# Index keys and head weights in one transfer, four row tiles asked for at once, in the front of a decoder layer

## What was changed

The index key weights (64 columns, loaded twice into the two halves of `Wik`) and the head weights (`Wiw`, 16 columns) become one tile `Wkw` of 144 columns: one load fills columns 64 to 143, and VectorE copies columns 64 to 127 to 0 to 63. Row tiles 0 to 3 are asked for without a wait, with two more staging buffers in the space of `acc[1]`; the gain row is asked for behind row tile 0. The query weights are asked for once the gains and row tile 1 have landed, not after the transposes of row tile 0. In group b = 0 the head weights are computed sooner, and both last key projections ahead of the queries.

```diff
-        Wik, Wiw = sb("Wik", [128, KC, 128], BF16, es), sb("Wiw", [128, KC, 16], BF16, es)
+        Wkw = sb("Wkw", [128, KC, 144], BF16, es)
...
-        x_in = [sem(f"f_x_in{i}") for i in range(2)]
+        x_in = [sem(f"f_x_in{i}") for i in range(4)]
+        xst += [acc[1][:, D * i:D * i + D] for i in range(2)]
...
-                l = [[("T", 0, 0)], [("T", 0, 1), ("N", 2, 0)], [("T", 1, 0)], [("T", 1, 1), ("N", 3, 0)], [("K", 0, 0), ("S", 2, 0)], [("K", 1, 0)],
-                     [("T", 2, 0)], [("T", 2, 1), ("S", 3, 0), ("N", 4, 0)], [("W", 0, 0)], [("T", 3, 0)], [("T", 3, 1), ("S", 4, 0), ("N", 5, 0)],
-                     [("I", 0, q) for q in range(4)], [("K", 2, 0)], [("I", 0, q) for q in range(4, 8)], [("K", 3, 0)]]
+                l = [[("T", 0, 0)], [("T", 0, 1), ("N", 2, 0)], [("T", 1, 0), ("S", 2, 0)], [("T", 1, 1), ("N", 3, 0)], [("W", 0, 0)], [("K", 0, 0)],
+                     [("T", 2, 0), ("S", 3, 0)], [("T", 2, 1), ("N", 4, 0)], [("K", 1, 0)], [("T", 3, 0)], [("T", 3, 1), ("S", 4, 0), ("N", 5, 0)],
+                     [("K", 2, 0)], [("K", 3, 0)], [("I", 0, q) for q in range(4)], [("I", 0, q) for q in range(4, 8)]]
...
         def run_pool():
-            for half in range(2):
-                wload(Wik[:, :, half * 64:(half + 1) * 64], w_in, C_IK, 64, ik_in)
-            wload(Wiw[:, :, :], w_in, C_IW, 16, iw_in)
+            wload(Wkw[:, :, 64:144], w_in, C_IK, 80, kw_in)
             pool.dma_start(out=kbias_b[:, :], in_=keybias[0:1, :].partition_broadcast(128), max_dma_last_dim=4096).then_inc(kb_in, 16)
-            pool.wait_ge(tp_pe, TPOS["T", 0, 1] + 1)
+            pool.wait_ge(g_in, 16)
+            pool.wait_ge(x_in[1], 16)
             wload(Wiq[0], w_in, C_IQ, 512, iq_in[0])
             wload(Wiq[1], w_in, C_IQ + 512, 512, iq_in[1])
...
+        def xslot(s):
+            return s if s < 4 else s % 2
...
-                    if s >= 2:
+                    if s == 4 or s == 5:
+                        sp.wait_ge(nst, s - 3)
+                    elif s >= 6:
                         sp.wait_ge(nst, s - 1)
-                    sp.dma_start(out=xst[s % 2], in_=xs[tile_of[s] * 128:(tile_of[s] + 1) * 128, :]).then_inc(x_in[s % 2], 16)
-                if s == 1:
+                    sp.dma_start(out=xst[xslot(s)], in_=xs[tile_of[s] * 128:(tile_of[s] + 1) * 128, :]).then_inc(x_in[xslot(s)], 16)
+                if s == 0:
                     brow(gain_b, norm_mix[0:1, :], g_in)
...
             dve_scale(0)
+            dve.wait_ge(kw_in, 16)
+            dve.tensor_copy(out=Wkw[:, :, 0:64], in_=Wkw[:, :, 64:128]).then_inc(fills, 1)
             dve_scale(1)
```

More of the change, by code:

```diff
@@ L378, in stage_front @@
         nss, nrs = ([sb(f"{n}{i}", [128, 1], F32, es) for i in range(2)] for n in ("nss", "nrs"))
-        ik_in, iw_in, iq_in, mask_out = wsem("f_ik_in"), wsem("f_iw_in"), [wsem(f"f_iq_in{i}") for i in range(2)], wsem("f_mask_out")
+        kw_in, iq_in, mask_out = wsem("f_kw_in"), [wsem(f"f_iq_in{i}") for i in range(2)], wsem("f_mask_out")
         g_in, kb_in, fills = sem("f_gains_in"), wsem("f_kbias_in"), sem("f_fills")
-        x_in = [sem(f"f_x_in{i}") for i in range(2)]
+        x_in = [sem(f"f_x_in{i}") for i in range(4)]
+        xst += [acc[1][:, D * i:D * i + D] for i in range(2)]
         xr_out = [sem(f"f_xr_out{i}") for i in range(4)]
@@ L518, in pe_task @@
                 if j == 0:
-                    pe.wait_ge(ik_in, 32)
+                    pe.wait_ge(kw_in, 16)
+                    pe.wait_ge(fills, 5)
                 pe.wait_ge(tp_dve, TPOS["T", j, 1] + 1)
-                proj(PJ[:, 0:128], lambda c: Wik[:, c, :], lambda c: xr[:, j % 4, c, :]).then_inc(pj_pe, 1)
+                proj(PJ[:, 0:128], lambda c: Wkw[:, c, 0:128], lambda c: xr[:, j % 4, c, :]).then_inc(pj_pe, 1)
                 return
@@ L525, in pe_task @@
                 if j == 0:
-                    pe.wait_ge(iw_in, 16)
-                proj(PJ[:, 0:16], lambda c: xr[:, 0, c, :], lambda c: Wiw[:, c, :]).then_inc(pj_pe, 1)
+                    pe.wait_ge(kw_in, 16)
+                proj(PJ[:, 0:16], lambda c: xr[:, 0, c, :], lambda c: Wkw[:, c, 128:144]).then_inc(pj_pe, 1)
             else:
@@ L576, in act_norm @@
         def act_norm(s):
-            act.wait_ge(x_in[s % 2], 16 * (s // 2 + 1))
+            act.wait_ge(x_in[xslot(s)], 16 if s < 4 else 16 * (s // 2))
             if s >= 2:
@@ L580, in act_norm @@
                 act.wait_ge(nrt, 2 * (s - 1))
-            act.activation(out=xn[s % 2], in_=xst[s % 2], func=AF.Square, scale=float(D ** -0.5),
+            act.activation(out=xn[s % 2], in_=xst[xslot(s)], func=AF.Square, scale=float(D ** -0.5),
                            accum_out=nss[s % 2][:, 0:1]).then_inc(nsq, 1)
@@ L627, in dve_scale @@
             dve.wait_ge(nrt, 2 * s + 2)
-            dve.scalar_tensor_tensor(out=xn[s % 2], in0=xst[s % 2], scalar=nrs[s % 2][:, 0:1], in1=gain_b,
+            dve.scalar_tensor_tensor(out=xn[s % 2], in0=xst[xslot(s)], scalar=nrs[s % 2][:, 0:1], in1=gain_b,
                                      op0=ALU.mult, op1=ALU.mult).then_inc(nst, 1)
```

## What the kernel has to compute

```python
D_MODEL, SEQ, IDX_HEADS, IDX_DIM, DSA_TOPK = 2048, 4096, 16, 64, 256
def hybrid_mixer(xn, w_in, lb, ...):          # xn = rms_norm(x, norm_mix)
    proj = xn @ w_in
    (hq, hf, hi, hg, aq, ak, av, iq, ik, iw) = jnp.split(proj, SPLIT_POINTS, axis=-1)
    ...
def dsa_group(q, k, v, q_idx, k_idx, w_idx, ...):
    w_idx = w_idx.astype(f32) * (IDX_HEADS ** -0.5 * IDX_DIM ** -0.5)
    ...
        logits = jnp.einsum('bthd,bsd->bths', qib, k_idx)
        idx_score = jnp.einsum('bth,bths->bts', wb, jax.nn.relu(logits))
        _, sel = lax.top_k(idx_score, top)
```

## The kernel as it stood

| what | us |
|---|---|
| median of 3 runs (3204.31 to 3632.03) | 3208.97 |
| the profiled execution, its own time | 3200.09 |
| its span, slowest core | 3198.5 |
| spans of all 8 cores | 3169.2 to 3198.5 |

### Its profile

The page is one execution under the profiler, slowest core; times in us unless marked ns, Lnnn a source line. Parts: engine busy times, 40 slices in busy tenths (PEclk is TensorE's granted clock), DMA queues, the critical chain, the costliest instruction groups (busy, mean ns, idle before and its releaser), DMA issues.

```text
span 3198.5 us, 54336 instructions; the slowest of 8 cores (3169.2 to 3198.5 us)
## 1 busy us (share of the span) xinstructions
PE 2826.2 (88%) x18232; PEld 1494.0 (47%) x18232; DVE 1556.6 (49%) x2804; ACT 1311.6 (41%) x2943; POOL 334.5 (10%) x349
## 2 busy tenths in 40 slices
PE   2666777879999999789999999897799999999999
PEld 1444433335555555446565656443444444444444
DVE  2467788527756776334333333234523525343345
ACT  2456767844444444345555555215522121111110
POOL 2211111002222222100000000000000000000000
PEclk7789999989999999899999999999999999999999
DMA  9334221363128312376536442663256363544543
GB/s 186 120 99 110 76 80 53 93 125 95 57 95 136 86 57 76 99 154 142 135 89 146 133 136 97 192 115 66 35 80 97 53 104 55 88 71 77 82 68 117
DMA packets 185818, 318.04 MB, mean 99 GB/s; under 512 B 29648, under 2 KB 130896, under 8 KB 178128
## 3 DMA queue, kind: packets, MB, share of 16 engines
q0 software_dynamic: 123904, 118.14, 26.1%
q1 hardware_dynamic: 61648, 196.43, 18.3%
HBM read 396.50 MB, written 36.18 MB: 135 GB/s over the span
## 4 chain that ended last, share of the span: by engine, by line
PE 68%; ACT 10%; DVE 9%; issue 5%; DMA 5%; POOLq 1%; SPq 0%; ACTq 0%; DVEq 0%; another core or an unknown queue 0%
PE ps L222 45%; PE ps L1312 13%; DMA Wh<-w_in 3%; PE fr_lg L545 2%; DVE A L1076 2%; DVE Wh L293 2%; PE fr_sm L557 2%; ACT R L621 2%; PE ps L1376 2%; PE ps L1363 2%; DVE X L628 1%; ACT X L581 1%; POOLq L99 1%; DMA gxk_b<-xkn 1%; DMA X<-xnTs 1%
## 5 line engine op out<-in xcount | busy, mean ns | idle before, releaser
L222 PE MATMUL ps<-Wh,Wh 128*128 128x512 bf16 x3584 | 780.3, 380 | 4.0 <-ACT Wh L1899 1.8
L222 PEld LDWEIGHTS ps<-Wh,Wh 128*128 128x128 bf16 x3584 | 350.9, 98 | 427.4 <-issue 8.6
L1312 PE MATMUL ps<-Wh,X 128*128 128x512 bf16 x2016 | 473.7, 380 | 29.2 <-DVE knp L1478 18.8
L2091 DVE TENSOR_TENSOR X<-ps,X 128x512 f32<-128x512 f32 x256 | 176.7, 691 | 474.5 <-PE ps L222 445.1
L222 PE MATMUL ps<-Wh,X 128*128 128x512 bf16 (+1 forms) x1824 | 360.5, 351 | 27.7 <-POOLq L99 15.6
L1939 ACT ACTIVATE hx<-ps 128x512 f32<-128x512 f32 x128 | 76.4, 597 | 690.3 <-PE ps L222 690.3
L621 ACT ACTIVATE R<-fr_lg,absw 128x1024 bf16<-128x1024 f32 (+1 forms) x320 | 308.4, 1031 | 54.6 <-PE fr_lg L545 52.3
L222 PE MATMUL ps<-X,Wh 128*128 128x128 bf16 (+1 forms) x2048 | 291.0, 299 | 18.6 <-ACT kk L933 18.6
L1523 DVE TENSOR_TENSOR ptm<-ptb,maskT 128x512 bf16<-128x512 bf16 x288 | 122.1, 425 | 351.6 <-ACT ptb L1450 342.0
L1312 PEld LDWEIGHTS ps<-Wh,X 128*128 128x128 bf16 x2016 | 187.2, 98 | 219.6 <-issue 36.9
L222 PEld LDWEIGHTS ps<-Wh,X 128*128 128x128 bf16 x1824 | 175.9, 98 | 177.5 <-issue 30.5
(11 more groups left out here) (226 smaller groups left out, 3113.2 us busy)
## 6 DMA issues: line engine op xcount, KB each, us to landing
X<-xnTs SPq DMA_DIRECT2D x48, 2048.0 KB, 9.2
xst<-xs SPq DMA_DIRECT2D x32, 1024.0 KB, 6.1
Wh<-w_down POOLq DMA_DIRECT2D x64, 512.0 KB, 11.6
Wh<-w_in POOLq DMA_DIRECT2D x8, 2048.0 KB, 24.9
xnTs<-xr SPq DMA_DIRECT2D x32, 512.0 KB, 6.8
Wh<-w_up POOLq DMA_DIRECT2D x8, 2048.0 KB, 25.4
Wu<-w_up POOLq DMA_DIRECT2D x8, 2048.0 KB, 25.0
Wh<-w_in POOLq DMA_DIRECT2D x12, 1024.0 KB, 23.8
```

Of the source, the lines that this page charges most:

```text
L222: i = pe.matmul(ps, lhs(c), rhs(c), start=(c == 0), stop=(c == n - 1))
L1312: m = pe.matmul(bank(G)[:, :], x[:, G % 4, c, :], w[:, c, :], start=(c == 0), stop=(c == KC - 1))
L2091: dve.tensor_tensor(out=hres[qt][:, n * 512:(n + 1) * 512], in0=ps[3 + d % 3][:, :], in1=hres[qt][:, n * 512:(n + 1) * 512], op=ALU.add).t ...
```

## Measured

Run time stayed within half a per cent, down by 0.29%.

| | before | after |
|---|---|---|
| median, us | 3207.8 | 3202.7 |
| ratio, 95% interval | | 0.9971 [0.9963, 0.9979] |
| profiled execution, its own time | 3200.09 | 3198.76 |
| its span, slowest core | 3198.5 | 3197.2 |
| spans of its cores, mean | 3185.7 | 3186.1 |

What follows compares the result with a forecast made beforehand. The prediction took waits on DMA before the first index logits (89.98 us) as the bound on what the change touches; 14 us from packets plus 2 from the key projection, 16 of 3209 us, gave 3193 us, between 3181 and 3207.

Steps and rivals of the forecast that it cites:

- The DMA queue is full, so asking sooner mostly reorders, and fewer packets save: Before the first index logits: DMA engines are full, so sooner requests mostly reorder the queue and only fewer packets save time.
- the DMA engines' busy share of 0.32 in 69 to 83 us: Late in the wait for the query weights: a share still 0.32, given as a sign that the DMA engines are full.
- 4096 small packets, at up to 78 ns each, are 10 to 20 us, likeliest 14: Casting queue, first 90 us: one 80-column load removes 4096 packets; 20 us at the 78 ns mean, estimated 10 to 20.
- The last key projection moves ahead into the wait, about 1.7 us: Between last query projection and first logit: the key projection, about 1.7 us with copy and hand-overs, moves into the wait.
- from the logits on the order of work is unchanged: From the first index logits to the end: the order of work stays the same, so the shift was expected to carry.
- The copy and its wait on VectorE are hidden: VectorE, front stage: the new copy of key columns and its wait fall while the query weights are still under way.
- The shift carries to the end: From the logits to the kernel's end: the saving of 14 + 2 = 16 us of 3209 was expected to remain.

## Looking back

### Why the prediction was right in direction and too large in size

The measured ratio, 0.9971 [0.9963, 0.9979], is a gain of 9.3 us (6.7 to 11.9) where 16 us were predicted; the median after, 3202.7 us, lies in the predicted range of 3181 to 3207 us, and the change stayed within 2%. Its terms did not come out that way: 14 us were put on the packets and 2 on the key projection, and the traces have 3.2 and 1.7 us, with another 2.9 us from an effect that was not foreseen. That the sum still lies in the range is in part luck.

**Main cause.** In the first 85 us each core waits for the query weights, of which the second half lands last. The change brings that landing sooner by loading key and head weights in one transfer, and it shortens the way from there to the last index logit by putting the last two key projections ahead of the query projections. Over eight kernels with the parts put in and taken out, the second half of the query projection started at 74.8 us as a mean with the merged load (five kernels, 74.0 to 75.6) and at 78.0 us without it (three, 76.6 to 79.0): 3.2 us. From there to the first logit it took 8.4 us with a key projection last and 6.7 us with both ahead: 1.7 us. From the first logit to the last it took 571.4 against 568.5 us: 2.9 us. The sum is 7.8 us, and 4.6 of them, the larger part, come from the order. The two traces show 6.3 us at the last logit, and the repeated runs 9.3 us. The whole times fit the sum but do not price its parts: with the three loads put back alone the gain was gone (ratio 1.0003 [0.9991, 1.0015]), the merged load alone gave 1.0001 [0.9988, 1.0015], and the order of the key projections alone 0.9979 [0.9954, 1.0003].

**"The DMA queue is full, so asking sooner mostly reorders, and fewer packets save."** Held in its conclusion. The query weights were asked for 5.4 us sooner, yet with the old three loads and the sooner requests the second half started at 78.5 us, against 76.6 before and 79.0 with only the key order changed. With the merged load it started at 74.0 to 75.0 us with the sooner requests and at 74.7 and 75.6 without them. But the queue was not full to its end: the DMA engines' busy share of 0.32 in 69 to 83 us, which the prediction took for a sign of it, means that two thirds of the engines' time were free while the second half was still under way.

**"4096 small packets, at up to 78 ns each, are 10 to 20 us, likeliest 14."** This is the step that failed, a term mis-sized: the packets taken away were worth 3.2 us at the landing of the second half. First, their price. The casting queue (the weights' transfers) lost 4128 packets, and its share of 90 us fell from 52.4% to 44.6% as a mean of the cores, 7.0 us of all 16 engines: 7.0 x 16 / 4128 is 27 ns a packet. With the merged load put alone into the kernel before it was 9.2 points, 32 ns. The packet records of the two traces say the same directly: before, 4096 packets of 128 B took 33 ns each and 2144 of 64 B or less took 25 ns, after, 2048 packets of 160 B took 38 ns, and the 4224 packets of about 1 KB, nearly all of them query weights, took 134 and 133 ns and three quarters of the queue's time before. The mean of 78 ns was made by these. A line through 128 B and 1 KB, an estimate of 18 ns and 0.11 ns a byte, gives 37 ns at 160 B, where 38 were measured. The Trainium skill, page "DMA: Bandwidth & Descriptors", section "Why small descriptors are slow (HBM only)", describes a small fixed overhead per packet on top of its bytes. The 25 to 38 ns for up to 160 B against 134 ns for 1 KB agree with a price that has a part of each kind. Second, the prediction let every us of engine time that was freed come back at the landing, and of these 7 to 8 us only 3.2 did. Two rows show that the two are not the same: in 15 to 22 us the share before was 1.45, so packet times overlap and add up to more than the time that passed, and in the last 4 us before the second half landed it was 0.16 on the slowest core of either kernel, so the end was not set by what all 16 engines can carry. How the rest divides between the two was not settled.

**"The last key projection moves ahead into the wait, about 1.7 us."** Held: 1.7 us. But the order was worth another 2.9 us that the prediction missed when it said "from the logits on the order of work is unchanged". The order was unchanged and TensorE's granted clock was not: 24 to 32 us behind the first logit it was 0.79 to 0.81 of full speed as a mean of the cores with a key projection last, and 0.92 to 1.00 with both ahead, and 64 matmuls of the next query projection took 4.87 us in one trace and 3.74 in the other. The time goes where the clock differs: of the 2.9 us, 1.6 stand at 34 us behind the first logit (the 12th ReLU comes at 32.5 us as a mean, not 34.1), and all of it at 121 us. And it goes with the clock core by core: with both key projections ahead, 32 cores had a clock of 1.00 in that stretch and took 568.2 us from first to last logit, and four had 0.79 and took 571.0; with a key projection last, two had 1.00 and took 569.7, and 22 had 0.79 and took 571.6. So the clock has most of the 2.9 us, as far as two and four cores on the other side can tell; whether it has all, and why the order in which the engine starts decides the clock 24 us later, was not shown. The page "TensorE: Matmul & The Clock Gate" of the Trainium skill, section "What's actually happening", says that the clock is set by how busy the engine has been lately. The case agrees so far as the same matmuls ran at different clocks behind a different order of work.

**"The copy and its wait on VectorE are hidden."** Held, although the wait was long. With four row tiles asked for at once the merged load took 27.2 us to land, against 15.6 us with two, and VectorE stood idle for 13.72 us. Moving the wait behind the transposes of row tile 1 finished the fourth row tile 6.9 us sooner and the first logit no sooner (81.6 against 80.9 us). The Trainium skill, page "DMA: Bandwidth & Descriptors", section "Queues, rings and completion order", has each DMA engine take turns between its queues. The later landing beside a deeper tile queue agrees.

**"The shift carries to the end."** Held as far as it can be seen: 6.3 us at the last logit in the traces, 9.3 us (6.7 to 11.9) in the runs. Between the two traces the later stages moved by 6.6 us of their own.

### What to carry to other kernels

Where a full DMA queue holds the start, count what leaves the queue, not how much sooner a transfer is asked for; price small packets by rows of small packets, since a queue's mean time can be that of its large ones (78 ns here, against 25 to 38); and do not take engine time freed for time saved, before the share of the engines just ahead of the landing was read (0.16 here). Work that can be done in the wait belongs ahead of the operation that the last transfer releases; here that was the larger part of the gain. With a gain of a few us in a kernel of some 3200 us, measure at a mark near the change on every core: one profiled execution of the whole says nothing.

### What the runs showed of the hardware

TensorE's granted clock behind a long wait depended on the order in which the engine resumed. With one projection of 16 matmuls between the query projection and the first logit, 22 of 24 cores had a mean clock of 0.79 in 24 to 32 us behind that logit and two had 1.00; without it, 32 of 36 had 1.00 and four 0.79.

The clock granted during a wait did not bring its end nearer. In 30 to 60 us it was 0.59 as a mean of the cores before and 0.93 after; in the kernel before alone, one core had 1.00 and started the second query half at 78.3 us, the seven others had 0.51 to 0.54 and started it at 71.8 to 82.2 us.

A load of 2048 short rows, asked for at 1.6 us, landed 15.6 us later with two row tiles and the gains asked for beside it, and 27.2 us later with four; for the last 10 us or so the query weights, asked for at 16.9 us as a mean, were beside it too.

A casting packet of 128 B took 33 ns, one of 160 B 38 ns and one of 1 KB 134 ns in the first 90 us, with many of them under way at once.
